# The start of the moving operands modulo 512 bytes, given to each feed-forward unit of the second phase by a table

## The edit

Each unit has `h` and `un` tensors of its own, at starts modulo 512 that a table gives: (0, 0) 0 and 64; (0, 1) 128 and 256; (1, 0) 448 and 320; (1, 1) 64 and 0. The start of the region of `t1`, `t2`, `t3` and the work region is brought to 192, so everything of the first phase and of the mixers in it goes from 288 to 192; `small` is halved, which makes the net move 96 bytes down. The work itself, its order and its waits are the same.

```diff
+BANK_SPAN = 512
+PHASE1_OFFSET = 192
+UNIT_OFFSETS = {(0, 0): (0, 64), (0, 1): (128, 256), (1, 0): (448, 320), (1, 1): (64, 0)}
...
-        small = fixed("small", [P, 64])
+        small = fixed("small", [P, 32])
...
+        top[0] += (base + PHASE1_OFFSET - top[0]) % BANK_SPAN
         ring_at = top[0]
...
-        un_hi = at("un_hi", 32, [P, HT, 2 * S], F32R)
-        un_lo = at("un_lo", 54.5, [P, HT, 2 * S], F32R)
+        h_of, un_of = {}, {}
+        for (l, which), (h_off, un_off) in UNIT_OFFSETS.items():
+            h_by, un_by = ((off - PHASE1_OFFSET) % BANK_SPAN / 1024 for off in (h_off, un_off))
+            h_of[l, 2 * which] = [at(f"h_{z}{l}{which}", k + h_by, [P, KT, 2 * S], F32R) for z, k in (("hi", 0), ("lo", 16))]
+            un_of[l, which] = [at(f"un_{z}{l}{which}", k + un_by, [P, HT, 2 * S], F32R) for z, k in (("hi", 32.5), ("lo", 55))]
+        h_of[0, 1] = h_of[1, 1] = h_hi, h_lo
...
-                return x_tiles(h_hi, h_lo, KT, slice(0, width)), made
+                return x_tiles(*h_of[l, j], KT, slice(0, width)), made
...
-                    uk = x_tiles(un_hi, un_lo, HT, slice(0, width))
+                    uk = x_tiles(*un_of[l, which], HT, slice(0, width))
```

More of the change, by code:

```diff
@@ L1094, in modulated @@
                         signal = h_hi_made if cols.stop == width else a_step
-                        do(ACT.Identity, h_hi[:, k, cols], t2[:, k % 2, cols],
+                        do(ACT.Identity, h_of[l, j][0][:, k, cols], t2[:, k % 2, cols],
                            bias=mod_col(l, 3 * j, k, s)).then_inc(signal, c.did(signal))
@@ L1105, in unit_hi @@
                         act.wait_ge(c.last, c.own())
-                        do(ACT.Copy, un_hi[:, t, 0:width], t2[:, t % 2, 0:width]).then_inc(unit_hi_made, c.did(unit_hi_made))
+                        do(ACT.Copy, un_of[l, which][0][:, t, 0:width], t2[:, t % 2, 0:width]).then_inc(unit_hi_made, c.did(unit_hi_made))
                     for t in range(HT):
@@ L1686, in modulated @@
                             signal = h_lo_made if cols.stop == width else v_step
-                            stt(h_lo[:, k - 1, cols], t2[:, (k - 1) % 2, cols], mod_col(l, 3 * j, k - 1, s),
-                                h_hi[:, k - 1, cols].bitcast(F32), ALU.add, ALU.subtract).then_inc(signal, c.did(signal))
+                            stt(h_of[l, j][1][:, k - 1, cols], t2[:, (k - 1) % 2, cols], mod_col(l, 3 * j, k - 1, s),
+                                h_of[l, j][0][:, k - 1, cols].bitcast(F32), ALU.add, ALU.subtract).then_inc(signal, c.did(signal))
             def unit_ffn(l, which, width):
@@ L1704, in unit_lo @@
                         dve.wait_ge(unit_hi_made, c.next(unit_hi_made))
-                        tt(un_lo[:, t, 0:width], t2[:, t % 2, 0:width], un_hi[:, t, 0:width].bitcast(F32), ALU.subtract).then_inc(unit_lo_made, c.did(unit_lo_made))
+                        tt(un_of[l, which][1][:, t, 0:width], t2[:, t % 2, 0:width], un_of[l, which][0][:, t, 0:width].bitcast(F32), ALU.subtract).then_inc(unit_lo_made, c.did(unit_lo_made))
                     for t in range(HT):
@@ L2246, in _, with modulated @@
             pe.wait_ge(phase_in, 48)
-            def modulated(width):
+            def modulated(l, j, width):
                 rs.seam()
@@ L2266, in unit_ffn @@
             def unit_ffn(l, which, width):
-                xk, made = modulated(width)
+                xk, made = modulated(l, 2 * which, width)
                 stream = ffn_stream((l, which))
@@ L2347, in mla @@
             def mla():
-                xk, made = modulated(2 * S)
+                xk, made = modulated(0, 1, 2 * S)
                 for q in range(4):
@@ L2443, in swa @@
             def swa():
-                xk, made = modulated(2 * S)
+                xk, made = modulated(1, 1, 2 * S)
                 for q in range(2):
```

## The computation

```python
x = first_block(x, p, ...)
for layer in range(2):                      # second_block: x is 256 tokens, xc 256 context tokens
    x  = x  + 0.5 * mx[2] * swiglu(modulate(rms_norm(x,  norm_g[layer, 0]), mx[0], mx[1]), ffn_w_in[layer, 0], ffn_w_out[layer, 0])
    xc = xc + 0.5 * mc[2] * swiglu(modulate(rms_norm(xc, norm_g[layer, 0]), mc[0], mc[1]), ffn_w_in[layer, 0], ffn_w_out[layer, 0])
    # mixer: mla in layer 0, swa in layer 1
    x  = x  + 0.5 * mx[8] * swiglu(modulate(rms_norm(x,  norm_g[layer, 2]), mx[6], mx[7]), ffn_w_in[layer, 1], ffn_w_out[layer, 1])
    if layer == 0:
        xc = xc + ...                       # the same for the context
return rms_norm(x, final_norm_g)
```

## Where the time went without the edit

| | before |
|---|---|
| time, median of 3 runs (us) | 3028.11 (3021.94 to 3031.66) |
| profiled execution: time, span (us) | 3028.77, 3027.0 |
| granted TensorE clock, mean over the span | 0.959 |
| busy: PE, PEld, DVE, ACT | 93%, 78%, 52%, 36% |
| chain that ended last: PE, DVE, ACT, issue, DMA | 84%, 9%, 3%, 3%, 1% |
| groups of `x_hi`, `x_lo` (first phase, 256 columns) | 3 of 1,344 matmuls |
| groups of `f_hi`, `f_lo` (first phase, 256 columns) | 3 of 512 matmuls |

### Its profile

The page is one execution under the profiler, slowest core; times in us unless marked ns, Lnnn a source line. Parts: engine busy times, 40 slices in busy tenths (PEclk is TensorE's granted clock), DMA queues, the critical chain, the costliest instruction groups (busy, mean ns, idle before and its releaser), DMA issues.

```text
span 3027.0 us, 45005 instructions
## 1 busy us (share of the span) xinstructions
PE 2806.1 (93%) x17184; PEld 2365.5 (78%) x17184; DVE 1561.8 (52%) x2274; ACT 1096.0 (36%) x1415; POOL 0.2 (0%) x4
## 2 busy tenths in 40 slices
PE   7899899989989969999979989999989999889897
PEld 7788799978779957777756667777767777667897
DVE  5676565667656563332464453333343333566655
ACT  3353453435445342232231432222232322335543
POOL 0000000000000000000000000000000000000000
PEclk9998999999999989999988999999999999989998
DMA  8445567554556734434422014434433445211463
GB/s 234 148 156 165 177 194 202 162 173 148 173 183 189 203 90 119 125 112 129 122 69 70 1 56 118 130 107 131 137 88 104 126 119 150 87 56 41 135 181 104
DMA packets 585234, 394.47 MB, mean 130 GB/s; under 512 B 43686, under 2 KB 579140, under 8 KB 584900
## 3 DMA queue, kind: packets, MB, share of 16 engines
q1 hardware_dynamic: 585028, 391.63, 44.7%
HBM read 390.54 MB, written 1.05 MB: 129 GB/s over the span
## 4 chain that ended last, share of the span: by engine, by line
PE 84%; DVE 9%; ACT 3%; issue 3%; DMA 1%; DVEq 0%; SPq 0%; ACTq 0%
PE bank L1929 84%; DVE w_lo L1209 3%; ACT w_hi L905 2%; DVE xs L1224 1%; DVE t L1224 1%; DMA raw<-in_ffn_w_out 1%; DVE t L1217 1%; DVE h_lo L1224 0%; ACT t L909 0%; DMA raw<-in_w_in 0%; DVE qk L1217 0%; DVE acc L1217 0%; DVE t L1221 0%; ACT x_hi L909 0%; DVE gates L1217 0%
## 5 line engine op out<-in xcount | busy, mean ns | idle before, releaser
L1209 DVE TENSOR_TENSOR w_lo<-raw,w_hi 128x2048 fp32r<-128x2048 f32 (+3 forms) x338 | 689.9, 2041 | 636.0 <-ACT w_hi L905 633.3
L905 ACT CAST w_hi<-raw 128x2048 fp32r<-128x2048 f32 (+3 forms) x338 | 575.0, 1701 | 827.9 <-PE bank L1929 402.6
L1929 PE MATMUL bank<-h_hi,w_hi 128*128 128x512 f32 (+1 forms) x1560 | 578.1, 371 | 54.2 <-DVE h_lo L1224 41.4
L1929 PE MATMUL bank<-h_lo,w_hi 128*128 128x512 f32 (+1 forms) x1560 | 573.5, 368 | 0.0
L1929 PE MATMUL bank<-h_hi,w_lo 128*128 128x512 f32 (+1 forms) x1560 | 572.8, 367 | 0.0
L1929 PE MATMUL bank<-x_hi,w_hi 128*128 128x256 f32 x1344 | 385.9, 287 | 30.9 <-DVE x_lo L1224 13.4
L1929 PEld LDWEIGHTS bank<-h_hi,w_hi 128*128 128x128 f32 x1560 | 297.3, 191 | 122.2 <-issue 57.3
L1929 PE MATMUL bank<-x_lo,w_hi 128*128 128x256 f32 x1344 | 378.6, 282 | 0.0
L1929 PE MATMUL bank<-x_hi,w_lo 128*128 128x256 f32 x1344 | 378.2, 281 | 0.0
L1929 PEld LDWEIGHTS bank<-h_lo,w_hi 128*128 128x128 f32 x1560 | 297.4, 191 | 53.1 <-issue 1.8
L1929 PEld LDWEIGHTS bank<-h_hi,w_lo 128*128 128x128 f32 x1560 | 297.0, 190 | 53.2
(11 more groups left out here) (281 smaller groups left out, 3761.1 us busy)
## 6 DMA issues: line engine op xcount, KB each, us to landing
raw<-in_ffn_w_in SPq DMA_DIRECT2D x176, 512.0 KB
raw<-in_ffn_w_out SPq DMA_DIRECT2D x64, 704.0 KB
raw<-in_w_in SPq DMA_DIRECT2D x40, 1024.0 KB
xs<-in_mod_w SPq DMA_DIRECT2D x36, 1024.0 KB, 6.6
raw<-in_mod_w SPq DMA_DIRECT2D x36, 1024.0 KB
raw<-in_w_ff_in SPq DMA_DIRECT2D x32, 1024.0 KB
raw<-in_w_ff_out SPq DMA_DIRECT2D x32, 1024.0 KB
raw<-in_w_out SPq DMA_DIRECT2D x8, 1024.0 KB
```

The source lines that it names most:

```text
L905: act.copy(w_hi[s][:, w], raw[at % SLOTS][:, w]).then_inc(hi_made, c.did(hi_made))
L1209: dve.tensor_tensor(w_lo[s][:, w], raw[r][:, w], w_hi[s][:, w].bitcast(F32), ALU.subtract).then_inc(lo_made, c.did(lo_made))
L1929: ins = pe.transpose(o, l, r) if transpose else pe.matmul(o, l, r, start=start, stop=stop)
```

## Forecast, written ahead of the run

The prediction took TensorE's matmul pace to set the time where the change acts. Its one term, 16 us off the units of 512 columns, took 3028 us to about 3013 us, with a range of 2985 to 3042 us.

## Measured

Run time stayed within half a per cent, down by 0.33%.

The changed kernel takes 3019.51 us (median of 15 runs, 3004.34 to 3026.24) against 3027.67 us for the kernel before (15 runs, 3021.94 to 3033.0). The ratio is 0.9967, with a 95% interval of 0.9954 to 0.9979: faster by 0.33%, 10 us by the ratio and 8 us by the medians. The profiled execution took 3018.59 us, with a span of 3016.8 us and a mean granted clock of 0.956.

The account below looks back on a forecast made before the run.

Parts of the forecast that it names:

- neither DMA nor the other engines bear on TensorE's pace: In the units' matmuls: the pace doesn't depend on other traffic, so a new place could remove no conflict with it.
- the 44 of the two rows: Matmuls said to begin in 10 us, equally with the DMA engines full and with none moving.
- the pace alone sets the time: Where the change acts, TensorE sets the time; nothing is added or removed, and the one term is the matmul pace.
- place is worth about 1.4%: Size of the effect of an operand's place on matmul pace: 118.3 against 116.7 ns for 256 columns.
- one comparison: 256-column matmuls: w_hi and w_lo moving at 0, 118.3 ns each, against h moving at 288, 116.7 ns.
- only the moving operand's own place could matter: For TensorE's pace in the units: the operand's own place was the only thing a new place could change; worth about 1.4%.
- starts go from an odd multiple of 32 bytes to multiples of 64: The reason given for 1.4% falling off the 1,109 us of the units of 512 columns.
- The 16 us of the sum: Gain forecast in the units of 512 columns: 1.4% off 4,752 matmuls, 1,109 us at 233.3 ns each.
- The last unit and the first phase were counted as unchanged: No gain or loss for the last unit's 1,584 matmuls, 185 us, and the first phase's 5,568, 650 us.

## Review

### Why the prediction was right about the direction, and where its steps failed

The main cause of the measured outcome: the pace of TensorE depends on how far the moving operand's start lies from the weights' start, modulo 256 bytes. The change put the units' operands at other distances, and in unit (0, 0), at distances 0 and 64, the pace went from 233.3 to 227.2 and 229.0 ns per matmul of 512 columns, which took the unit from 404.8 to 396.3 us, 8.5 of the 10.2 us by which the profiled execution is shorter. That it is the distance and not the moving operand's own place is shown by moving the weights alone: the kernel before, with only its weights begun 32 bytes later, ran its three units of 512 columns at 227.2 ns and took 3015.66 us against 3030.42.

Mean pace of 512 columns by distance, from all six traces (ns per matmul):

```
distance    0      64     128    192    32     224
pace      227.2  229.0  232.3  233.3  233.3  233.3
```

The entry for 128 is that of weights at 0; with the weights at 128 and the same distance it was 232.8. The entries for 64 and 224 also hold with the roles exchanged: in mla the weights are the moving operand, and their pace went from 233.3 ns (0 less 288, distance 224) to 229.6 ns (0 less 192, distance 64).

Point by point:

- That neither DMA nor the other engines bear on TensorE's pace held: VectorE and ScalarE were as busy as before (1561.1 and 1095.7 us against 1561.8 and 1096.0), and at equal distance the matmuls of 512 columns in the units had the same pace in all traces, within 0.5 ns. The Trainium skill, page "SBUF — State Buffer", section "SBUF: two separate sides", says that accesses of DMA and of engines to SBUF can't contend; the trace agrees, with 43 matmuls begun in 10 us at a DMA share of 1.01 and 42 at 0.00 (the prediction took the 44 of the two rows for matmuls that begin there; the rows count those that lie in the window). That the pace alone sets the time held in part: in (0, 1) a wait for weights took back half of the gain, as shown below.
- That place is worth about 1.4% was a size read from one comparison, weights moving against `h` moving in the swa mixer. It is not one size: from 0 to 2.6% (227.2 against 233.3 ns) for 512 columns. In that comparison both operands had changed roles, so it compared distance 224 with distance 32, at 256 columns; at 512 columns these two have the same pace, 233.3 ns. That the partner had moved was noted and not followed.
- The step that failed is the reason for the gain: that only the moving operand's own place could matter, and that starts go from an odd multiple of 32 bytes to multiples of 64. The places 192 and 448 are multiples of 64 and stayed at 233.3 ns; with the weights at 32 and the operands left at 288 no start is such a multiple, and all matmuls of 512 columns in the units went to 227.2. It is the distance to the weights that counts.
- The 16 us of the sum assumed the same 3.3 ns for all 4,752 matmuls of 512 columns. By measured paces (1,056 matmuls with `h` and 528 with `un` in each unit) it is 6.1 x 1,056 + 4.3 x 528 = 8.7 us in (0, 0), 1.0 x 1,056 + 6.0 x 528 = 4.2 us in (0, 1) and 4.3 x 528 = 2.3 us in (1, 0), 15.2 us together. That this total comes near the predicted 16 is luck: large and absent gains average to it.
- Of these 15.2 us the profiled execution shows 8.5 + 1.3 + 0.9 = 10.7. Unit (0, 0) kept all but 0.2 us; with the units' places alone, at the same paces, it was 6.5 us shorter than before. In (0, 1) two things took back some 3 of the 4.2 us. The chain that ended last passes over a transfer of weights in each pass, and the waits of TensorE at its end (transfer, split on ScalarE and VectorE, then VectorE's `xs`, for which TensorE waits) grew from 0.55 to 1.64 us and from 0.58 to 1.51. And the norm's sum ahead of the unit took 0.95 us longer, at half the clock. The lines, first before, then after: the norm's sum and the first pass's transfer in the chain, the two matmuls that waited in the timeline (the wait stands in brackets), and the window of the norm's sum:

```profile
1792.56 1.14 PE bank L1929 x2
...
1940.63 7.71 DMA raw<-in_ffn_w_out
...
1957.06 0.50 PE L1929 MATMUL bank<-un_hi,w_hi 128*128 128x512 f32 x1 [0.55 <-DVE xs L1224]
...
2152.43 0.50 PE L1929 MATMUL bank<-un_hi,w_hi 128*128 128x512 f32 x1 [0.58 <-DVE xs L1224]
...
1792.56:1795.00 2.44, 1.12 (x2) 0.29 (x2) 0.95 (x3) 0.70 (x2) 0.00 (x0) 1.00 0.01 3
```

```profile
1784.74 2.09 PE bank L1937 x2
...
1932.96 8.40 DMA raw<-in_ffn_w_out
...
1950.09 0.50 PE L1937 MATMUL bank<-un_hi,w_hi 128*128 128x512 f32 x1 [1.64 <-DVE xs L1232]
...
2144.33 0.50 PE L1937 MATMUL bank<-un_hi,w_hi 128*128 128x512 f32 x1 [1.51 <-DVE xs L1232]
...
1784.74:1798.06 13.32, 6.04 (x11) 3.63 (x12) 9.68 (x22) 5.09 (x11) 0.00 (x0) 0.50 0.00 1
```

In (1, 0) that wait grew only from 0.47 to 0.77 us in the first pass, and the second pass shows none before or after. More of its loss is the clock: it stood at 0.50 for 13.65 us at the start of the unit, with TensorE busy for 5.99 us, against 10.24 and 3.72 us before. So a faster matmul pace met the arrival of the weights in (0, 1) above all; that the chain passes over a transfer isn't enough to show a loss, as after the change it does so in (0, 0) too.

- The last unit and the first phase were counted as unchanged. They changed: in the last unit `un` went from 116.7 to 120.0 ns and `h` to 117.8, and the stage is 0.8 us longer; the chain shows its second halves waiting for the weights' split on ScalarE and VectorE, so the slower `un` costs little. In the first phase `x` went from 116.8 to 115.4 ns and `f` from 116.7 to 117.8, (1.4 x 4,032) less (1.1 x 1,536), or 4 us of gain, which the half clock hid in the profiled execution: some 90 matmuls of the second layer took 22 us at a granted clock of 0.50, where before they took 15 us at 1.00.

What stays open: the two parts don't add up. The units' places alone brought 12 us and the move of the region alone 8 to 9, both together 10. The last unit accounts for some 2 us of that (1.0 us gained at 192, 0.8 lost by its table). The mean granted clock may be another part: 0.958 over the runs of before and of the units alone, 0.955 with the region at 192, 0.954 in the changed kernel, where the fastest run had 0.959 (3004.34 us) and the slowest 0.952 (3026.24 us). Straight lines through the runs of one kernel give 1.2 us (17 runs of the kernel before) to 2.2 us (15 of the changed kernel) more for each 0.001 of clock less, so the 0.004 may be worth 5 to 9 us, an estimate; it isn't shown that the clock causes it. Why it is lower with the region at 192 wasn't found. The intervals, about 4 us to either side each, leave room for the rest.

### What to carry to other kernels

Where matmuls follow one another without a gap, look at the distance between starts and compare it with columns over clock. If there is a remainder that no other engine's traffic changes, vary the distance between the moving operand and the stationary one modulo 256 bytes, at both widths in use: it costs nothing but an offset, and here 0 was best for 512 columns and worst of those seen for 256. Move the operand that all products share, the weights here, before giving every partner a place of its own, and read the pace in the trace, since the total mixes it with the clock and with waits.

### What the runs showed of the hardware that was not expected

The pace of an fp32r matmul with a weight load for each depends on where the stationary operand lies, not only the moving one: moved by 128 bytes, the weights alone took `h` of unit (0, 0) from 227.2 to 232.8 ns and `h` of (0, 1) from 232.3 to 227.2. The Trainium skill, page "TensorE: Matmul & The Clock Gate", section "Part 2: What happens when you issue a matmul", says that TensorE has two independent read ports into SBUF and that loading the next weights doesn't take read bandwidth from the running matmul. The measured paces don't fit that as a full account, since the weights' place alone changes the matmul's pace by up to 2.6%; the measurement decides. By which path the two reads meet is not shown by any run here.

Which distance is best turns round between the two widths: at distance 0 a matmul of 512 columns takes 227.2 ns, the least seen, and one of 256 columns 120.0 ns, the most seen for a steady pace; at distance 32 it is 233.3 and 116.7. At distance 192 matmuls of 256 columns have no single pace: `h` in the swa mixer ran at 117.8 ns in the changed kernel and at 113.4 with the region moved alone, the operands being at the same places in both. What else decides there wasn't tried.
